# Gate and up products as interleaved pairs of 64-row tiles whose output chunks swap banks halfway

## What was changed

For every slice but the first of a part, a matmul over 128 rows of the contraction becomes two matmuls over 64 rows each, issued one behind the other: rows 0 to 63 into the bank of one output chunk and rows 64 to 127 into the bank of the other. The slice has four sections of 24 such pairs: gate with rows 0 to 63 into chunk 0 and rows 64 to 127 into chunk 1; up in the same way; gate with the two chunks exchanged; up with the two chunks exchanged. A new semaphore `first_rows` counts the ends of the two accumulations of a first section, and the second section of the same weight waits for them. The low part of up is now waited for behind the first section; `gu_full` rises for gate behind the third section and for up behind the fourth. The number of matmuls in a slice's gate and up goes from 96 to 192. The down product and the other engines' code are as before.

```diff
--- before.py
+++ after.py
@@ -488,6 +488,7 @@
         sec_hi_ready = sem("sec_hi_ready")
         sec_split = sem("sec_split")
         keys_padded = sem("keys_padded")
+        first_rows = sem("first_rows")
         swa_free = [sem(f"swa_free{i}") for i in range(2)]
         ab_ready = sem("ab_ready")
         ab_hi_ready = sem("ab_hi_ready")
@@ -966,11 +967,38 @@
                                 m = chunk(c, kc)
                     m.then_inc(gu_full, 1)
 
+                def rows_of(sl, w, swap):
+
+                    if swap == 0:
+                        pe.wait_ge(w_split[w], slices_at(l, ph, sl + 1))
+                        if w == 0:
+                            pe.wait_ge(gate_taken, slices_at(l, ph, sl))
+                        else:
+                            pe.wait_ge(hid_done, at(l, TG, gub + sl * 2 + 2))
+                    else:
+                        pe.wait_ge(first_rows, at(l, 4 * (NSL - 1) * 2, 4 * (ph * (NSL - 1) + sl - 1) + 2 * w + 2))
+                    hi, lo = [t[:, :].rearrange("p (c n) -> p c n", n=FS) for t in (w_hi[w], w_lo[w])]
+                    for kc in range(KC):
+                        for j, (wt, ht) in enumerate(((hi, h_hi), (hi, h_lo), (lo, h_hi))):
+                            for g in range(2):
+                                c, r = g ^ swap, slice(g * HD, (g + 1) * HD)
+                                m = mm(score[2 * w + c][:, :], wt[r, kc, c * P:(c + 1) * P], ht[r, kc, :],
+                                       start=swap + kc + j == 0, stop=swap == 1 and kc == KC - 1 and j == 2,
+                                       skip_group_check=True)
+                                if swap == 0 and kc == KC - 1 and j == 2:
+                                    m.then_inc(first_rows, 1)
+                    if swap == 1:
+                        m.then_inc(gu_full, 1)
+
                 def up(sl, par):
-                    half(sl, 0)
                     if isinstance(sl, int) and sl == 0:
+                        half(sl, 0)
                         sum_squares(l * 3 + 2 * ph, ffn_sq, 1)
-                    half(sl, 1)
+                        half(sl, 1)
+                        return
+                    for swap in range(2):
+                        for w in range(2):
+                            rows_of(sl, w, swap)
 
                 def down(sl, par, last):
                     pe.wait_ge(w_split[2], slices_at(l, ph, sl + 1))
```

## The computation

```python
def swiglu(h, w_gate, w_up, w_down):
    return (jax.nn.silu(h @ w_gate) * (h @ w_up)) @ w_down

for l in range(DEPTH):                                     # DEPTH = 2
    x = x + 0.5 * swiglu(rmsnorm(x, ffn1_norm[l]), ffn1_w_gate[l], ffn1_w_up[l], ffn1_w_down[l])
    ...                                                    # the attention mix
    x = x + 0.5 * swiglu(rmsnorm(x, ffn2_norm[l]), ffn2_w_gate[l], ffn2_w_up[l], ffn2_w_down[l])
```

## Baseline

| | before |
|---|---|
| median of 3 executions | 2830.27 us (2825.37 to 2830.65) |
| span of the profiled execution | 2830.3 us, beside an own time within those of the line above |
| TensorE matmul busy | 2745.5 us (97%), 12970 matmuls |
| TensorE weight load busy | 2211.7 us (78%), 12970 loads |
| VectorE busy | 1763.0 us (62%) |
| ScalarE busy | 1111.5 us (39%) |
| share of the chain that ended last | TensorE 86%, VectorE 5%, DMA 3%, ScalarE 2%, issue 2% |
| gate and up on that chain (L953, L954, L955) | 11% each |
| granted TensorE clock in the feed-forward parts | 0.9 or more in every slice of the page; 1.00 at 200 to 210 us |

### One profiled run, no edit

One profiled execution on the slowest core, in us unless ns is written; L12 is line 12 of the kernel. 1 busy time (PEld: TensorE's weight loads), 2 busy tenths in 40 slices (PEclk: granted clock), 3 DMA queues, 4 the chain that ended last, 5 costly groups with the idle time before them and its releaser, 6 DMA issues.

```text
span 2830.3 us, 34408 instructions
## 1 busy us (share of the span) xinstructions
PE 2745.5 (97%) x12970; PEld 2211.7 (78%) x12970; DVE 1763.0 (62%) x2590; ACT 1111.5 (39%) x1534; POOL 61.0 (2%) x38
## 2 busy tenths in 40 slices
PE   8999999999999999999999999999999999979996
PEld 6888878687788887888878687788887878768884
DVE  6566556673665657556556673665658644478896
ACT  4121233575421214121233575421215443357775
POOL 0000000000000000000000000000000000012120
PEclk9999999999999999999999999999999999989998
DMA  7222243300323223222243100423223212279995
GB/s 201 89 89 95 92 87 83 62 2 27 134 89 111 96 89 104 89 89 89 90 94 83 40 2 27 134 89 109 99 96 79 75 60 75 105 268 371 369 369 231
DMA packets 245317, 324.40 MB, mean 115 GB/s; under 512 B 68480, under 2 KB 214024, under 8 KB 232800
## 3 DMA queue, kind: packets, MB, share of 16 engines
q1 hardware_dynamic: 237872, 309.83, 33.2%
q0 software_dynamic: 5584, 11.02, 1.5%
q10 hardware_dynamic: 1760, 2.23, 0.2%
HBM read 317.28 MB, written 14.16 MB: 117 GB/s over the span
## 4 chain that ended last, share of the span: by engine, by line
PE 86%; DVE 5%; DMA 3%; ACT 2%; issue 2%; DVEq 1%; SPq 1%; ACTq 0%; POOLq 0%
PE score L953 11%; PE score L954 11%; PE score L955 11%; PE acc L1310 8%; PE acc L1006 7%; PE acc L984 5%; PE acc L985 5%; PE acc L986 5%; PE score L1498 3%; PE acc L1066 3%; PE score L1045 3%; PE acc L1498 2%; PE turn L1054 2%; DMA arena<-in_expert_w_gate 1%; PE acc L998 1%
## 5 line engine op out<-in xcount | busy, mean ns | idle before, releaser
L2179 DVE SCALAR_TENSOR_TENSOR x_T<-acc,x_T 128x512 f32<-128x512 f32 x352 | 243.0, 690 | 404.7 <-PE acc L986 404.4
L953 PE MATMUL score<-h_hi,gate_hi 128*128 128x512 f32 x704 | 275.6, 391 | 6.2 <-DVE gate_lo L2084 6.1
L953 PE MATMUL score<-h_hi,up_hi 128*128 128x512 f32 x704 | 275.5, 391 | 0.0
L954 PE MATMUL score<-h_lo,gate_hi 128*128 128x512 f32 x704 | 275.0, 391 | 0.0
L955 PE MATMUL score<-h_hi,gate_lo 128*128 128x512 f32 x704 | 274.9, 390 | 0.0
L955 PE MATMUL score<-h_hi,up_lo 128*128 128x512 f32 x704 | 273.9, 389 | 0.0
L954 PE MATMUL score<-h_lo,up_hi 128*128 128x512 f32 x704 | 273.9, 389 | 0.0
L984 PE MATMUL acc<-hid_hi,down_hi 128*128 128x512 f32 x640 | 250.4, 391 | 1.9 <-DVE x_T L2179 1.6
L985 PE MATMUL acc<-hid_lo,down_hi 128*128 128x512 f32 x640 | 249.1, 389 | 0.0
L986 PE MATMUL acc<-hid_hi,down_lo 128*128 128x512 f32 x640 | 249.1, 389 | 0.0
L1679 ACT ACTIVATE exp_tile<-probs 128x512 f32<-128x512 f32 x88 | 50.8, 625 | 407.8 <-DVE probs L2150 407.8
(11 more groups left out here) (475 smaller groups left out, 5874.3 us busy)
## 6 DMA issues: line engine op xcount, KB each, us to landing
weights<-in_ffn_w_gate SPq DMA_DIRECT2D x44, 1024.0 KB, 5.2
weights<-in_ffn_w_up SPq DMA_DIRECT2D x44, 1024.0 KB, 5.2
weights<-in_ffn_w_down SPq DMA_DIRECT2D x44, 1024.0 KB, 5.4
arena<-in_expert_w_gate SPq DMA_DIRECT2D x32, 1024.0 KB, 6.7
arena<-in_expert_w_up SPq DMA_DIRECT2D x32, 1024.0 KB, 7.1
weights<-in_expert_w_down SPq DMA_DIRECT2D x30, 1024.0 KB, 5.9
weights<-in_w_in SPq DMA_DIRECT2D x23, 1024.0 KB, 5.4
weights<-in_w_out SPq DMA_DIRECT2D x6, 1024.0 KB, 5.1
```

What stands on the lines that cost most here:

```text
L953: mm(ps, hi[:, kc, cols], h_hi[:, kc, :], start=kc == 0, stop=False, skip_group_check=True)
L954: mm(ps, hi[:, kc, cols], h_lo[:, kc, :], start=False, stop=False, skip_group_check=True)
L2179: V.scalar_tensor_tensor(x_T[:, c, :], acc[c % 2][:, :], 0.25, x_T[:, c, :], ALU.mult, ALU.add).then_inc(acc_free[c % 2], 1)
```

## Measured

Run time went up by 2.5%.

| | time | ratio to before |
|---|---|---|
| before | 2830.46 us median (2825.37 to 2835.83) | |
| after | 2900.52 us median (2899.59 to 2903.03) | 1.0248, 95% interval 1.0234 to 1.0263 |

The change makes the kernel 70 us slower, 1.75 us for each of the 40 slices that it touches if the loss is shared out evenly. The profiled execution after has a span of 2898.5 us, 68 us more than the one before.

A forecast was written before the change was run, and what follows sets the result against it. TensorE was taken to bound the feed-forward parts. A slice of 6.63 + 0.07 + 72 x 0.218 = 22.4 us against 21.75 gave 26 us more, 51 at 0.2266 a pair; 32 was taken, 2862 us, range 2836 to 2900.

The forecast's parts named there:

- VectorE ends up's low part 6.63 us after the slice's start, and that comes back in every slice: Feed-forward slices: up's weights are needed 5.2 us in, but VectorE finishes their low part only at 6.63 us, every slice.
- The halves of a pair run together: TensorE's 64-row pairs: both halves run concurrently, as existing pairs starting 0.01 us apart do, losing some 4 ns per pair.
- A pair costs about 0.218 us: Gate and up on TensorE: an fp32r pair takes about 0.218 us, or 0.2266 if it keeps a whole matmul's loss.
- the forecast's two sums: Over 40 slices: 0.65 us more each, 26 us, at 0.218 a pair; 1.27 us more each, 51 us, at 0.2266.
- Gating costs nothing: Gating, now behind the third section, still ends about when the first down chunk does and should cost nothing.
- Between the two I take 32: Whole kernel: a loss of 32 us, chosen between 26 and 51 us, giving 2862 us; slower was given 0.82.
- The way to the other side: VectorE's low part in time and pairs at 0.2133 us: 40 x 1.3 us saved, 2779 us; faster was given 0.09.

## Looking back

### Why the direction was right and the loss twice as large as forecast

The main cause: the change needs the low part of the up weights after a quarter of a slice's gate and up products in place of half, VectorE cannot deliver it by then, and TensorE stands 1.09 us in 36 of the 40 slices, with 0.10 us more for the restart. 36 x 1.19 = 43 of the 70 us. With the new order of the sections but whole 128-row matmuls the kernel lost 55 us. With the low part of up made earlier the changed kernel lost 27 us in place of 70. With both edits, so that neither the wait nor the pairs were left, it lost 3.8 us. The two partial losses, 55 and 27, add up to 12 us more than 70: some 8 us because the change to 64-row pairs falls into the wait where there is one (1.33 us of wait with whole matmuls, 1.09 with pairs), and some 4 us because the low part made earlier costs a little itself.

- "VectorE ends up's low part 6.63 us after the slice's start, and that comes back in every slice": right to the hundredth, in 36 of the 40 slices. In the slice read after the change the slice would have started at 215.54 + 0.23 = 215.77 us and the low part ended at 222.40, 6.63 us later. TensorE began again 0.14 us behind it, where 0.07 was put.
- "The halves of a pair run together": right. Alone, a 64-row matmul of 512 columns took 0.229 us and a pair 0.227. With the row groups one after the other the kernel took 3548.8 us. The Trainium skill says the same, in "TensorE: Matmul & The Clock Gate", Part 3: matmuls on distinct row groups run concurrently. Here the trace agrees.
- "A pair costs about 0.218 us": this step failed. Pairs took 0.227 us like whole matmuls, so the saving behind the wait was nil. 72 x 0.0087 = 0.63 us a slice, 25 us, are the difference between the forecast's two sums, 26 us at 0.218 and 51 us at 0.2266; the 32 us that it took lay near the lower one. The 0.218 came from pairs of plain f32 matmuls elsewhere in the kernel, whose columns take two cycles each and which showed almost nothing beyond their columns. That was no effect of pairing: whole f32 matmuls of the kernel before show nothing more either, as 14 of 128 columns between 636.40 and 637.96 us take 0.111 us each against 0.107 for the columns alone. What an fp32r matmul takes beyond its 512 columns is 0.0133 us, 32 cycles at 2.4 GHz. As far as the runs go it is a fixed cost of each matmul: with two matmuls of 256 columns for each of 512 it came twice (0.120 us each, 50 us more in all), and with 64 weight columns or with 64 rows it was not smaller. What it is spent on stays open. Each half of a pair pays it, and both pay at the same time, so the pair saved nothing.
- Left out of the sum, and so put at nothing: the change between 128-row and 64-row matmuls. It costs 0.20 us each way, 16 us in the 40 slices where nothing hides it. In the changed kernel the way into the pairs lies before the wait and only shortens it, so the way back alone adds to the forecast's sum: 0.21 us a slice, 8 us. With six more such changes in a slice the loss went from 70 to 107 us, 6 x 0.2 x 40 = 48 us less the 8 us of the one that fell into the wait. The Trainium skill has it in "TensorEngine Tiling (Array Packing)", Key Properties: changing the tiling mode drains TensorE. The trace agrees for the row shapes: the next matmul starts 0.32 us behind the last, and the one behind it another 0.33 to 0.34, in place of 0.23. The first weight load of the new shape starts with its own matmul, at 215.85 us, where in the stream a load starts with the matmul before; when the array is empty no row shows. With 64 of the 128 weight columns in the gate and up matmuls there was no such step at the change (212.63 to 212.86 to 213.09 us).
- "Gating costs nothing" was right: no wait of TensorE hangs on it in the slices read.

The sum by what was measured: 36 x (1.09 wait + 0.10 restart + 0.41 two changes of shape + 0.12 steps of 0.23 us behind restarts) = 62 us, 3 us in the four slices without a late low part, and 3 us outside the feed-forward parts, against 68 between the two profiles and 70 between the medians. "Between the two I take 32" leant on a saving that no row had shown at one cycle a column. In the forecast's own terms a slice was 1.27 us longer with pairs at 0.2266 us, 51 us in all. What that sum still lacked is 0.07 us more for the release, 0.10 for the restart, 0.21 for the way back to 128 rows and 0.07 in slow steps: 0.45 us a slice, which brings the 1.27 to the 1.72 read. So 19 of the missing 38 us are the price of a pair, and nearly all of the rest are these small terms, which the sum had too small or not at all.

The way to the other side, the low part in time and pairs at 0.2133 us, 2779 us, is closed by the changed kernel with the low part of up made earlier: there it was in time, a pair still took 0.227 us, and the kernel lost 27 us.

The 3.8 us that remain with the new order and the earlier low part, without pairs, are 0.11 us a slice: one step in the down products takes 0.29 us (205.55 to 205.84 us), and the steps behind it 0.23 to 0.24. It stands just behind the down addition that the first half of the low part had held up (it ended at 205.45 us); that this is the cause is likely, but no run tests it.

### What to carry to other kernels

Before the same work is cut into tiles that run side by side, ask what the full-size instruction loses and whether each tile loses it as well: here both halves of a pair paid the 0.0133 us, and the pair cost what the whole had cost. Take a rate only from rows of the same type and the same cycles per column. When an order is changed so that an input is needed earlier, lay the time at which its maker is done over the new time of need; that single subtraction, 6.63 - 5.44 = 1.19 us, with the 0.14 us until TensorE starts again, is the wait of 1.33 us that whole matmuls showed, and it was most of the result. A delay that lies before such a wait costs nothing, and one behind it costs in full: two changes of shape were paid here, and only one of them was felt.

### What the runs showed of the hardware

- An fp32r matmul stream cost its columns at one cycle each plus 0.0133 us for every matmul at the two lengths run (0.2267 us for 512 columns, 0.120 for 256), and no less with 64 rows (0.227 to 0.229) or 64 weight columns (0.230).
- A stream that changes between 128-row and 64-row matmuls loses 0.20 us at each change. A restart behind a wait loses 0.10 us on its second step on top of the wait: the second weight load starts 0.10 us behind the first matmul (222.64 against 222.54 us), where in the stream it starts with it.
- Two 64-row halves may run side by side even if they are not issued in turn: with 24 of one group ahead of 24 of the other, the last three of one and the first three of the next overlapped, and about one partner in four ran alongside.
